# Weight tiles of three large matrices split between the SP and the POOL queue

## The chip, the cores and the metric

The kernel runs on the 8 cores of one Trainium2 chip. All cores run the same program on different data; they don't exchange anything. The metric is the device time of the slowest core in microseconds. The kernel before takes 419.86 us (median of 3 runs, 419.69 to 419.97).

## The reference

One layer of a streaming encoder on 256 tokens of width 2048, in float32:

```
h  = rmsnorm(x)
proj = h @ w_in                                  # 2048 x 2880: z_a (2048), c_q, c_kv, k_rope (832 together)
out_a = gmlp_mixer(z_a)                          # gelu, norm, masked 128x128 mix per head, gate
out_b = mla_mixer(c_q, c_kv, k_rope)             # w_uq, w_ukv, QK norm, rope, chunk-causal softmax attention
x  = x + concat(out_a, out_b) @ w_out            # 2048 x 2048
# PEER: product-key retrieval of experts that are one neuron each
q  = rmsnorm(x) @ w_q                            # 2048 x 2048, 8 heads x 2 halves x 128
s  = q . subkeys;  top 16 of each half, top 16 of the 256 sums -> 16 experts per token and head, softmax gate g
a  = gelu(u_tab[experts] . x)
x  = x + sum(g * a * v_tab[experts])             # rows of 2048 floats from two tables of 16384 rows
```

Each core owns 32 of the 256 tokens. It computes the latent projections (c_kv, k_rope) for all 256 tokens, the gating values v for 128 tokens, and everything else for its own 32.

## The kernel before, in words

**The ring.** All weights and all gathered expert rows pass through `ring`, 14 slots (`SLOTS`) of 128 partitions x 2048 floats, 1 MiB each. Tile n lies in slot n % 14. The order of the tiles is fixed: 8 of `w_lat` (0 to 7, 832 KiB each), 4 of `w_uq` (8 to 11, 768 KiB), 2 of `w_ukv` (12, 13), 16 of `w_z` (14 to 29, `Z0` = 14), 16 of `w_out` (30 to 45, `OUT0` = 30), 16 of `w_pq` (46 to 61, `Q0` = 46), and then from `G0` = 62 the gathers: 32 tiles of rows of the table u and 32 of the table v, alternating, 128 rows of 8 KiB each. Below, Z3 is the fourth tile of `w_z` (tile 17), and OUT and Q are used in the same way. Z0, OUT0 and Q0 are even, and so is 14: odd tiles always lie in odd slots.

**Who loads.** SP's program (`block.sync`) issues all the weight loads in this order on its hardware queue. `load(n, ...)` first waits on `freed(n - SLOTS)`, which for weights means that TensorE has used tile n - 14 (`w_used`, a counter that every weight tile raises by one), and raises `slot_in[n % 14]` on landing. Between them SP loads the constants, `ws` and `x_quad` (after Z15) and `subkeys` (1 MiB, after OUT15).

**Who uses.** TensorE (`block.tensor`) uses the tiles strictly in order; `slot(n)` waits for `landed(n)`. Its stages: the latents (tiles 0 to 7), norms and transposes, `w_uq`, then `w_ukv` in two passes (keys, values), `key_norms`, the 16 Z tiles with the pieces of the attention between them, the 16 OUT tiles (with the spatial mix after OUT3 and a transpose after OUT5), the second norm, and the 16 Q tiles.

**Retrieval.** Q0 to Q7 are the weights of heads 0 to 3 (half 0), Q8 to Q15 those of heads 4 to 7 (half 1). In the tensor program `turn_retrieval(0)` stands behind Q8, `key_scores(0)` behind Q9, and `spread_picks(0)` behind Q13; VectorE picks the top 16 between the last two (`top_keys`, `top_pairs`, `expert_of_pairs`). `spread_picks` gives the row numbers `idx`. For half 1 the same three steps follow Q15.

**Gathers.** POOL's program (`block.gpsimd`) prepares constants, rotates the shared key (L313 to L321, once ScalarE has written `ckv`), masks `ws` (L325), builds `pick_row` (L330), and then issues the 64 gathers on its software queue: each waits for `idx_ready` of its half, and for its slot. VectorE takes the product with a u tile (L660), TensorE adds up the v tiles (L943). After the last v tile the result is added and stored.

Of the kernel before, what the change touches and what calls it, by code (L numbers as in the profile page):

```python
# [57 lines left out]
SLOTS = 14  # L58
N_LAT, N_UQ, N_UKV, N_Z, N_OUT, N_Q = KD // 2, Q_RANK // P, KV_RANK // P, KD, KD, KD
# [3 lines left out]
Z0 = UKV0 + N_UKV  # L63
OUT0 = Z0 + N_Z
Q0 = OUT0 + N_OUT
G0 = Q0 + N_Q
# [4 lines left out]
OUT_ORDER = list(range(HEADS, KD)) + list(range(HEADS))  # L71
# [24 lines left out]
def build(nc, d, out):  # L96
    ctx = ExitStack()

    def sb(name, shape, dt=F32):
        return ctx.enter_context(nc.sbuf_tensor(name, shape, dt))  # L100

    def sem(name):
        return ctx.enter_context(nc.semaphore(name))

    with ctx:
        ring = sb("ring", [P, SLOTS, D])
# [86 lines left out]
        def const(name):  # L193
            return consts[:, CONSTS[name]]

        def pattern(name):
            return patterns[:, PATTERNS[name]]
# [4 lines left out]
        def gain_row(name):  # L202
            return gain_rows[:, GAIN_ROWS[name]]
# [12 lines left out]
            "idx_ready pick_row_set xb_ready dots acts coef_ready v_used y_ready y_sent dve_step pool_step").split()}  # L216
        xt_in = [sem(f"xt_in{c}") for c in range(4)]
        slot_in = [sem(f"slot_in{s}") for s in range(SLOTS)]
        side_in = [sem(f"side_in{s}") for s in range(SIDES)]
        rows_in = [sem(f"rows_in{s}") for s in range(SLOTS)]  # L220

        def landed(n):

            if n < G0:
                return slot_in[n % SLOTS], 16 * (n // SLOTS + 1)
            return rows_in[(n - G0) % SLOTS], 16 * ((n - G0) // SLOTS + 1)

        def freed(n):

            if n < G0:  # L230
                return S["w_used"], n + 1
            what, tile = GATHERS[n - G0]
            return (S["dots"] if what == "u" else S["v_used"]), tile + 1

        def counted(eng, s):

            count = [0]

            def step(ins):
                count[0] += 1  # L240
                ins.then_inc(s, 1)
                eng.wait_ge(s, count[0])
            return step
# [5 lines left out]
        def repeat(v, n):  # L249

            return v.unsqueeze(1).to_broadcast((P, n, v.shape[1]))
# [4 lines left out]
        @block.sync  # L256
        def _(sp):
            def load(n, src, width=D):
                if n >= SLOTS:

                    sp.wait_ge(*freed(n - SLOTS))
                sp.dma_start(ring[:, n % SLOTS, 0:width], src).then_inc(slot_in[n % SLOTS], 16)

            for n in range(N_LAT):
                if n < 4:
                    sp.dma_start(xt[:, 4 * n:4 * n + 4, :], d["xt"][:, 4 * n:4 * n + 4, :]).then_inc(xt_in[n], 16)
                if n == 0:
                    sp.dma_start(gains[:, :], d["gains"]).then_inc(S["gains_in"], 16)
                    sp.dma_start(quarter_rows[0:QUADS, :], d["quarter_rows"]).then_inc(S["quarter_rows_in"], 16)
                load(LAT0 + n, d["w_lat"][n], 2 * LAT)  # L270
                if n == 4:
                    sp.dma_start(consts[:, :], d["consts"]).then_inc(S["consts_in"], 16)
            for n in range(N_UQ):
                load(UQ0 + n, d["w_uq"][n], HEADS * QK)
            for n in range(N_UKV):
                load(UKV0 + n, d["w_ukv"][n])
            for n in range(N_Z):
                load(Z0 + n, d["w_z"][n])
            sp.dma_start(ws[:, :, :], d["ws"]).then_inc(S["ws_in"], 16)
            sp.dma_start(x_quad[:, :], d["x_quad"]).then_inc(S["x_quad_in"], 16)  # L280
            for n in range(N_OUT):
                load(OUT0 + n, d["w_out"][OUT_ORDER[n]])

            sp.wait_ge(S["w_used"], OUT0)
            sp.dma_start(subkeys, d["subkeys"]).then_inc(S["sub_in"], 16)
            for n in range(N_Q):
                load(Q0 + n, d["w_pq"][n])

            for side in range(SIDES):
                sp.wait_ge(S["y_ready"], side + 1)  # L290
                sp.dma_start(out[side], xn[:, side * SC:(side + 1) * SC]).then_inc(S["y_sent"], 16)
            sp.wait_ge(S["y_sent"], SIDES * 16)


        @block.gpsimd
        def _(pool):
            G = nc.gpsimd
            step = counted(pool, S["pool_step"])
            G.memset(krt[:, :], 0.0)
            G.memset(krsq[:, :], 0.0)  # L300
            G.memset(qrt[:, :, :], 0.0)
            G.memset(ones[:, :], 1.0).then_inc(S["zeros_set"], 1)
            step(G.memset(patterns[:, :], 0.0))
            step(G.affine_select(out=ident, in_=ident, compare_op=ALU.not_equal, fill=1.0, base=0, pattern=[[-1, P]], channel_multiplier=1))
            G.iota(pattern("count"), [[1, TOPK]], base=0, channel_multiplier=0, allow_small_or_imprecise_dtypes=True).then_inc(S["ident_set"], 1)


            pool.wait_ge(S["consts_in"], 16)
            pool.wait_ge(S["rows_set"], 2)
            pool.wait_ge(S["ckv_out"], 2)  # L310
            kr = ckv[:, :, KV_RANK:KVC]
            cos, sin = rope_k[:, :, 0, :], rope_k[:, :, 1, :]
            G.tensor_copy(kcat[:, :, ROPE:2 * ROPE], kr)  # L313
            step(G.tensor_tensor(krot[:, 4], kr, repeat(gain_row("kr"), NB), ALU.mult))
            first, second = krot[:, 4, :, 0:HR], krot[:, 4, :, HR:ROPE]
            G.tensor_tensor(krot[:, 0, :, 0:HR], first, cos, ALU.mult)
            G.tensor_tensor(krot[:, 1, :, 0:HR], second, sin, ALU.mult)
            G.tensor_tensor(krot[:, 2, :, 0:HR], first, sin, ALU.mult)
            step(G.tensor_tensor(krot[:, 3, :, 0:HR], second, cos, ALU.mult))
            G.tensor_tensor(kcat[:, :, 0:HR], krot[:, 0, :, 0:HR], krot[:, 1, :, 0:HR], ALU.subtract)  # L320
            G.tensor_tensor(kcat[:, :, HR:ROPE], krot[:, 2, :, 0:HR], krot[:, 3, :, 0:HR], ALU.add).then_inc(S["kcat_ready"], 1)  # L321


            pool.wait_ge(S["ws_in"], 16)
            G.tensor_tensor(ws[:, :, :], ws[:, :, :], repeat(const("causal"), HEADS), ALU.mult).then_inc(S["ws_masked"], 1)  # L325

            pool.wait_ge(S["patterns_set"], 1)

            pool.wait_ge(S["w_used"], OUT0)
            G.tensor_tensor(pick_row, pattern("parity").unsqueeze(2).unsqueeze(1).to_broadcast((P, PAIRS, 2, P // 2)),  # L330
                            pattern("pair_of").unsqueeze(2).unsqueeze(3).to_broadcast((P, PAIRS, 2, P // 2)), ALU.mult).then_inc(S["pick_row_set"], 1)

            for g, (what, tile) in enumerate(GATHERS):
                half, pair = divmod(tile, PAIRS)

                pool.wait_ge(S["idx_ready"], half + 1)

                pool.wait_ge(*freed(G0 + g - SLOTS))  # L338
                if (what, tile) == ("v", TILES - 1):
                    for side in range(SIDES):  # L340
                        G.indirect_dma_start(ring[:, (G0 + g) % SLOTS, side * D // SIDES:(side + 1) * D // SIDES], None,
                                             d["peer_v"].rearrange("e (a n) -> (e a) n", a=SIDES),
                                             bass.IndirectOffsetOnAxis(idx_last[:, side:side + 1], 0)).then_inc(side_in[side], 16)
                    continue
                G.indirect_dma_start(ring[:, (G0 + g) % SLOTS, :], None, d["peer_" + what],  # L345
                                     bass.IndirectOffsetOnAxis(idx[:, half, pair:pair + 1], 0)).then_inc(rows_in[g % SLOTS], 16)
# [97 lines left out]
        def _(dve):  # L444
# [211 lines left out]
            for n in range(TILES):  # L656
                use = USE_OF["u", n]
                dve.wait_ge(*landed(use))
                dve.wait_ge(S["xb_ready"], n + 1)
                V.tensor_tensor_reduce(junk, ring[:, use % SLOTS, :], psum[:, 4:8, :].rearrange("p b n -> p (b n)"),  # L660
                                       1.0, 0.0, ALU.mult, ALU.add, dot[:, n:n + 1]).then_inc(S["dots"], 1)

                dve.wait_ge(S["dots"], n + 1)
                coefficients(n)
# [7 lines left out]
        def _(pe):  # L672
# [12 lines left out]
            def slot(n):  # L685
                pe.wait_ge(*landed(n))
                return ring[:, n % SLOTS, :]
# [347 lines left out]
```

## Time and profile before

| | |
|---|---|
| time, 3 runs | 419.69, 419.86, 419.97 us |
| profiled execution | span 418.6 us on its slowest core, core 3; cores from 414.9 to 418.6 us |
| between span and median of the runs | 1.3 us |
| busy share: TensorE, VectorE, POOL, ScalarE | 66%, 36%, 17%, 9% |
| HBM read | 133.32 MB, 319 GB/s over the span |

The profiled execution has no time of its own beside its span, so the span stands for it: it lies 1.3 us under the median of the runs, which counts what comes ahead of the first and behind the last instruction. The page gives busy shares by engine, then the span in 40 slices (10.5 us each), the DMA queues, and the chain of work that ended last. Of the shares none but the DMA's comes close to the whole span, so the reader should go to the slices and the chain first.

### The profile page before, as it was taken

The page shows a single profiled execution, that of the slowest core. Times are in us where ns is not written, and L with a number is a line of the kernel's source. Part 1 is how long each engine was busy: PE and PEld are TensorE (multiplying, and loading weights), DVE is VectorE, ACT ScalarE, POOL GpSimd, SP SyncE. Part 2 cuts the span into 40 slices and gives each one's busy share as a digit, 9 for nine tenths or more (in the row PEclk, how much of TensorE's full clock was granted, in tenths as well). Part 3 has the DMA queues.
Part 4 walks back from the last instruction along what each step waited for, and adds up shares of the span by engine and source line. Part 5 has one row for each costly group of instructions (what it writes and reads, how often), then busy time and mean ns, then how long its engine had stood idle before and what let it go on. Part 6 is the DMA issues. An engine that isn't in the chain of part 4 may idle for free. (4 is left out here: it accounts for less than half of the span.)

```text
span 418.6 us, 3606 instructions; the slowest of 8 cores (414.9 to 418.6 us)
## 1 busy us (share of the span) xinstructions
PE 277.5 (66%) x1439; PEld 88.8 (21%) x1439; DVE 151.8 (36%) x253; ACT 38.9 (9%) x91; POOL 70.5 (17%) x86
## 2 busy tenths in 40 slices
PE   3869699999985556457733864664664665564663
PEld 1435364463321002112211110110110110010110
DVE  2270333510032002802646574344334344424343
ACT  3220223121020001001011000000000000000000
POOL 1000200000030000000174343332322322330000
PEclk9989789997999555855555595566566555655575
DMA  7999999999999999999389999999999999999994
GB/s 192 307 329 332 337 346 338 328 335 336 335 333 341 338 336 326 334 333 341 145 242 323 337 341 333 333 346 330 337 332 327 342 339 340 333 333 321 346 332 178
DMA packets 19897, 133.82 MB, mean 320 GB/s; under 512 B 2340, under 2 KB 2852, under 8 KB 5288
## 3 DMA queue, kind: packets, MB, share of 16 engines
q1 hardware_dynamic: 10520, 66.47, 47.8%
q0 software_dynamic: 9360, 67.11, 47.6%
q8 instruction: 11, 0.18, 0.2%
q14 instruction: 6, 0.05, 0.0%
HBM read 133.32 MB, written 0.26 MB: 319 GB/s over the span
## 5 line engine op out<-in xcount | busy, mean ns | idle before, releaser
L660 DVE CUSTOM_DVE_ANT_0 sq<-ring,psum 128x2048 f32<-128x2048 f32 x32 | 73.2, 2287 | 91.4 <-PE psum L927 86.4
L943 PE MATMUL psum<-ring,coef 128*32 128x512 f32 x248 | 55.6, 983 | 70.3 <-DMA ring<-in_peer_v,idx 67.1
L927 PE MATMUL psum<-xt,ht 96*128 96x512 bf16 x128 | 56.7, 595 | 7.3 <-DVE dot L660 7.3
L345 POOL DMA_INDIRECT ring<-in_peer_u,idx x32 | 30.5, 953 | 156.3 <-DVE idx L642 83.1
L682 PE MATMUL psum<-ring,xt 128*32 128x256 f32 x256 | 28.0, 584 | 14.9 <-DMA ring<-in_w_pq 14.9
L345 POOL DMA_INDIRECT ring<-in_peer_v,idx x31 | 29.0, 936 | 30.8 <-PE psum L943 20.8
L819 PE MATMUL psum<-ring,ht 128*128 128x512 f32 x64 | 33.8, 652 | 0.0
L682 PE MATMUL psum<-ring,mixt 128*32 128x512 f32 x128 | 22.3, 799 | 11.8 <-DMA ring<-in_w_out 11.7
L927 PEld LDWEIGHTS psum<-xt,ht 96*128 96x128 bf16 x128 | 13.6, 128 | 70.9 <-issue 52.4
L943 PEld LDWEIGHTS psum<-ring,coef 128*32 128x32 f32 x248 | 6.7, 132 | 95.2 <-issue 80.7
L704 PE MATMUL psum<-ring,ht 128*128 128x320 f32 x64 | 24.0, 502 | 0.0
L440 ACT ACTIVATE dot_act<-dot 128x1 f32<-128x1 f32 x32 | 6.5, 203 | 183.0 <-DVE dot L660 183.0
L682 PE MATMUL psum<-ring,ht 128*32 128x128 f32 (+1 forms) x256 | 18.1, 356 | 6.8 <-DMA ring<-in_w_lat 6.8
L456 DVE CUSTOM_DVE_ANT_0 sq<-sq 128x1024 f32<-128x1024 f32 x1 | 3.5, 3490 | 36.4 <-ACT sq L411 36.4
L682 PEld LDWEIGHTS psum<-ring,xt 128*32 128x32 f32 x256 | 9.1, 150 | 32.7 <-DMA ring<-in_w_pq 24.3
L819 PEld LDWEIGHTS psum<-ring,ht 128*128 128x128 f32 x64 | 11.6, 202 | 14.2 <-issue 14.2
L653 DVE TENSOR_SCALAR coef<-patterns,dot_act,gates 128x32 f32<-128x32 f32 x32 | 9.6, 300 | 11.0 <-DVE dot L660 10.3
L704 PEld LDWEIGHTS psum<-ring,ht 128*128 128x128 f32 x64 | 11.9, 207 | 6.7 <-issue 4.6
L568 DVE TENSOR_TENSOR x<-psum,x_quad 128x512 f32<-128x512 f32 x1 | 0.7, 692 | 29.4 <-PE psum L682 29.4
L682 PEld LDWEIGHTS psum<-ring,ht 128*32 128x32 f32 x256 | 5.2, 112 | 28.8 <-issue 19.0
L476 DVE TENSOR_TENSOR ht<-xt,gains 128x1024 f32<-128x1024 f32 x4 | 4.9, 1226 | 15.3 <-DMA xt<-in_xt 15.0
L589 DVE MAX8 sv<-sq 128x8 f32<-128x128 f32 x4 | 1.0, 286 | 25.9 <-ACT sq L433 25.9
(193 smaller groups left out, 191.0 us busy)
## 6 DMA issues: line engine op xcount, KB each, us to landing
ring<-in_w_z SPq DMA_DIRECT2D x16, 1024.0 KB, 30.7
ring<-in_w_out SPq DMA_DIRECT2D x16, 1024.0 KB, 27.9
ring<-in_w_pq SPq DMA_DIRECT2D x16, 1024.0 KB, 34.7
ring<-in_w_lat SPq DMA_DIRECT2D x8, 832.0 KB, 19.9
ring<-in_w_uq SPq DMA_DIRECT2D x4, 768.0 KB, 27.8
xt<-in_xt SPq DMA_DIRECT2D x4, 512.0 KB, 13.0
ring<-in_w_ukv SPq DMA_DIRECT2D x2, 1024.0 KB, 27.0
ht<-in_subkeys SPq DMA_DIRECT2D x1, 1024.0 KB, 33.8
```

Source lines behind the costliest of these rows:

```text
L345: G.indirect_dma_start(ring[:, (G0 + g) % SLOTS, :], None, d["peer_" + what], bass.IndirectOffsetOnAxis(idx[:, half, pair:pair + 1], 0)).t ...
L440: A(dot_act[:, n:n + 1], dot[:, n:n + 1], ACT.Gelu_apprx_tanh).then_inc(S["acts"], 1)
L456: return V.tensor_tensor_reduce(junk_, x, x, 1.0, 0.0, ALU.mult, ALU.add, st[:, cols])
L476: V.tensor_tensor(ht[:, ks, :], xt[:, ks, :], over(gain("mix")[:, ks], SEQ), ALU.mult).then_inc(S["ht_done"], 1)
L589: ins = V.max(sv[:, a, 0:8], sc[:, a, :])
L653: V.tensor_scalar(coef[:, n % 2, :], patterns[:, a:a + T], dot_act[:, n:n + 1], gates[:, half, pair:pair + 1], ALU.mult, ALU.mult).then_in ...
L660: V.tensor_tensor_reduce(junk, ring[:, use % SLOTS, :], psum[:, 4:8, :].rearrange("p b n -> p (b n)"), 1.0, 0.0, ALU.mult, ALU.add, dot[:, ...
L682: ins = MM(psum[T * j:T * (j + 1), b, 0:width], stationary, moving[:, j * width:(j + 1) * width], start=first, stop=last)
L704: ins = MM(bank[1 + b][:, 0:KVC], ht[:, k, b * P:(b + 1) * P], w[:, a * LAT + Q_RANK:(a + 1) * LAT], start=k == 0, stop=k == KD - 1)
L819: MM(bank[4 + m], ht[:, k, 0:P], w[:, GW + m * QC:GW + (m + 1) * QC], start=k == 0, stop=k == KD - 1)
L927: ins = MM(bank[4 + j], pick_row[0:PARTS * T, n % PAIRS].rearrange("p a n -> p (a n)"), x_rows[0:PARTS * T, QC * j:QC * (j + 1)], start=Tr ...
L943: ins = MM(psum[T * j:T * (j + 1), 2, :], coef[:, n % 2, :], w[:, :, j, :], start=n == 0, stop=n == TILES - 2)
```

## The change

Of `w_z`, `w_out` and `w_pq` SP loads the even tiles only (8 each). POOL loads the odd ones on its software queue, with semaphores `pool_in` of its own. They stand in POOL's program at these places: Z1, Z3, Z5, Z7 ahead of the rotation of the shared key; Z9 to Z15 and OUT1 to OUT9 ahead of the wait for `ws`; OUT11, OUT13, OUT15 behind it; Q1 to Q15 behind `pick_row` and ahead of the gathers. The waits for free slots are the same as before, tile by tile.

```diff
 def landed(n):
+    if Z0 <= n < G0 and n % 2:
+        return pool_in[n % SLOTS], 16 * (n // SLOTS)
     if n < G0:
         return slot_in[n % SLOTS], 16 * (n // SLOTS + 1)
...
 # SP
-            for n in range(N_Z):
+            for n in range(0, N_Z, 2):
                 load(Z0 + n, d["w_z"][n])
...
-            for n in range(N_OUT):
+            for n in range(0, N_OUT, 2):
                 load(OUT0 + n, d["w_out"][OUT_ORDER[n]])
...
-            for n in range(N_Q):
+            for n in range(0, N_Q, 2):
                 load(Q0 + n, d["w_pq"][n])
...
 # POOL
+            def load(n, src):
+                pool.wait_ge(*freed(n - SLOTS))
+                G.dma_start(ring[:, n % SLOTS, :], src).then_inc(pool_in[n % SLOTS], 16)
+
+            for n in range(1, 8, 2):
+                load(Z0 + n, d["w_z"][n])
             pool.wait_ge(S["consts_in"], 16)
...
+            for n in range(9, N_Z, 2):
+                load(Z0 + n, d["w_z"][n])
+            for n in range(1, 10, 2):
+                load(OUT0 + n, d["w_out"][OUT_ORDER[n]])
             pool.wait_ge(S["ws_in"], 16)
             G.tensor_tensor(ws[:, :, :], ws[:, :, :], repeat(const("causal"), HEADS), ALU.mult).then_inc(S["ws_masked"], 1)
+            for n in range(11, N_OUT, 2):
+                load(OUT0 + n, d["w_out"][OUT_ORDER[n]])
...
             G.tensor_tensor(pick_row, ...)
+            for n in range(1, N_Q, 2):
+                load(Q0 + n, d["w_pq"][n])
```

## Rows read from the trace of the kernel before

**Rows 1.** The page's 40 slices: DMA share in tenths, GB/s.
```profile
DMA  7999999999999999999389999999999999999994
GB/s 192 307 329 332 337 346 338 328 335 336 335 333 341 338 336 326 334 333 341 145 242 323 337 341 333 333 346 330 337 332 327 342 339 340 333 333 321 346 332 178
```

**Rows 2.** The page's DMA queues: packets, MB, share of 16 engines' span.
```profile
q1 hardware_dynamic: 10520, 66.47, 47.8%
q0 software_dynamic: 9360, 67.11, 47.6%
```

**Rows 3.** The chain that ended last; start us, us, what.
```profile
326.60 41.10 DMA ring<-in_peer_v,idx
...
370.57 40.73 DMA ring<-in_peer_v,idx
...
415.99 0.42 DVE xn L669
```

**Rows 4.** Windows: stretch, its us, busy us by engine, TensorE clock, DMA share, GB/s.
```profile
140.00:150.00 10.00, 5.80 (x24) 0.60 (x24) 0.00 (x0) 0.00 (x0) 0.00 (x0) 0.50 1.00 338
...
200.00:205.00 5.00, 3.01 (x31) 0.98 (x28) 4.69 (x17) 0.31 (x2) 0.00 (x0) 0.50 0.51 195
205.00:210.00 5.00, 4.83 (x43) 2.12 (x36) 0.93 (x7) 0.00 (x0) 1.84 (x2) 0.50 0.07 29
...
300.00:400.00 100.00, 57.21 (x192) 10.50 (x192) 41.54 (x48) 3.25 (x16) 23.45 (x26) 0.57 0.99 334
```

**Rows 5.** Timeline of the retrieval; start us, us, engine, line, operation, idle before it.
```profile
192.57 1.94 PE L682 MATMUL psum<-ring,xt 128*32 128x256 f32 x16 [0.50 <-DMA ring<-in_w_pq]
194.28 1.08 PE L889 MATMUL psum<-ht,xt 128*32 128x128 f32 x16
...
204.36 1.93 PE L682 MATMUL psum<-ring,xt 128*32 128x256 f32 x16 [0.53 <-DMA ring<-in_w_pq]
206.23 1.04 PE L899 MATMUL psum<-patterns,picks 128*128 128x16 f32 x4
...
209.30 1.93 PE L682 MATMUL psum<-ring,xt 128*32 128x256 f32 x16 [0.17 <-DMA ring<-in_w_pq]
```

**Rows 6.** Timeline of POOL.
```profile
46.80 0.29 POOL L313 COPY kcat<-ckv 128x128 f32<-128x128 f32 x1 [44.10 <-ACT ckv L369]
...
104.77 0.72 POOL L325 TENSOR_TENSOR ws<-ws,consts 128x256 f32<-128x256 f32 x1 [54.93 <-DMA ws<-in_ws]
121.24 3.60 POOL L330 TENSOR_TENSOR ht<-patterns 128x2048 bf16<-128x2048 f32 x1 [15.75 <-PE psum L682]
207.89 1.15 POOL L345 DMA_INDIRECT ring<-in_peer_u,idx  x1 [83.05 <-DVE idx L642]
209.31 0.94 POOL L345 DMA_INDIRECT ring<-in_peer_u,idx  x1 [0.27 <-PE psum L682]
```

**Rows 7.** Timeline of TensorE, latents to keys: starts of tiles 2, 4, 6, the end, `w_uq`, `w_ukv`.
```profile
20.06 0.43 PE L682 MATMUL psum<-ring,ht 128*32 128x128 f32 x8
...
31.49 0.43 PE L682 MATMUL psum<-ring,ht 128*32 128x128 f32 x8
...
38.01 0.43 PE L682 MATMUL psum<-ring,ht 128*32 128x128 f32 x8
...
44.44 0.50 PE L712 MATMUL psum<-ones,sq_sum 128*128 128x1 f32 x4
...
55.83 4.45 PE L746 MATMUL psum<-ckvt,ring 128*128 128x256 f32 x19
```

**Rows 8.** The page's DMA issues: tile, count, KB each, us from issue to landing.
```profile
ring<-in_w_out SPq DMA_DIRECT2D x16, 1024.0 KB, 27.9
...
ring<-in_w_ukv SPq DMA_DIRECT2D x2, 1024.0 KB, 27.0
```

**Rows 9.** Timelines of SP (the `w_ukv` issues) and of TensorE (OUT8, OUT9, OUT15).
```profile
24.23 3.06 SPq L262 DMA_DIRECT2D ring<-in_w_ukv  x2
...
134.67 1.06 PE L682 MATMUL psum<-ring,mixt 128*32 128x512 f32 x8 [2.44 <-DMA ring<-in_w_out]
137.52 1.93 PE L682 MATMUL psum<-ring,mixt 128*32 128x512 f32 x8 [1.79 <-DMA ring<-in_w_out]
...
156.62 1.93 PE L682 MATMUL psum<-ring,mixt 128*32 128x512 f32 x8 [1.50 <-DMA ring<-in_w_out]
```

**Rows 10.** Waits: engine, line, waited for; us in total, times, longest.
```profile
PE psum L682 <- DMA ring<-in_w_out: 11.7, 8, 2.4
...
SPq L262 <- PE psum L757: 9.6, 1, 9.6
```

More of the change, by code:

```diff
@@ L218, in build @@
         slot_in = [sem(f"slot_in{s}") for s in range(SLOTS)]
+        pool_in = [sem(f"pool_in{s}") for s in range(SLOTS)]
         side_in = [sem(f"side_in{s}") for s in range(SIDES)]
```

## The prediction

> **What bounds the kernel now.** I read the 40 slices first [rows 1]: the DMA share is 9 tenths or more from the second slice to the last but one, but for two slices at about 200 to 215 us. So the 16 DMA engines are the bound of two long stretches, and what lies between is a hole. The queues come next [rows 2]: the two stretches are of equal size, 66.5 MB of weights on the hardware queue and 67.1 MB of gathers on the software queue, and each costs the engines the same (47.8% and 47.6% of the span). The windows say that the rate is the same too: 338 GB/s among the weights, 334 among the gathers [rows 4]. One tile of 1.0486 MB at 336 GB/s is 3.12 us. The chain of waits [rows 3] ends in transfers that are 41 us from issue to landing, that is 13 tiles in line: from the first gather on, the end is set by the sum of bytes. What sets the time is therefore the moment at which the gathers begin, and nothing in the weight phase counts unless it moves that.
>
> The hole is the place to look at. DMA share falls to 0.51 in 200 to 205 us and to 0.07 in 205 to 210 [rows 4], since the weights are in and POOL gets its first row numbers only at 207.89 [rows 6]. Two things come together there [rows 5]. Half 0's scores need Q9 used (started 192.57); 194.28 L889, then ScalarE and VectorE, and the picks are ready shortly before L899 at 206.23: the way from the start of Q9 to the first gather is 207.89 - 192.57 = 15.3 us. And L899 stands behind Q13 in TensorE's order, which ends at 206.3. Both gates open within 1 us of each other, so a delay of either goes one for one into the start of the gathers, and into the end.
>
> **What the change removes.** SP issues 24 of 48 tiles less. SP's issuing is no cost now: its queue is always ahead, 27.9 us for an OUT tile or 9 tiles in line [rows 8]. Gain 0. Nor does the number of bytes change. If the software queue moved a tile at another rate than the hardware queue, 24 tiles would feel it; the two rates of rows 4 differ by 1.2% (338 to 334), so the 24 x 3.12 = 75 us could change by 0 to +0.9 us. Slices differ by more than that, so I take 0.
>
> **What it adds on POOL.** 24 issues. The nearest row is an indirect issue, 0.94 us [rows 6], so 23 us in all, in stretches in which POOL stands idle (44.10, 54.93, 15.75 and 83.05 us ahead of its works in rows 6). All POOL's loads wait on `w_used`. Z7 needs tile 7 used; `ckv`, for which the key rotation waits at 46.80, needs that as well, so the rotation isn't held: at most 1 us for the issue. The mask of `ws` now stands behind OUT9 (Z11 used, well ahead of OUT3, which needs it): 0. Q15's load needs Q1 used, some 40 us ahead of the first gather: 0. If POOL were late anywhere it would be the odd tiles that come late; that is a rival below.
>
> **What it moves: the order of arrival.** Before, one queue delivers tile after tile; TensorE always gets the next tile that it needs. Now two queues are served side by side. POOL can issue Z1, Z3, Z5, Z7 as soon as tiles 1, 3, 5, 7 are used: at about 20.0, 31.4, 38.0 and 44.2 us [rows 7], while SP still has the latents, `w_uq` and `w_ukv` in line (it issued `w_ukv` at 24.23 to 27.29, landing 27.0 us later, 51 to 54 us [rows 8, 9]). With equal shares each of POOL's four tiles delays what is behind it on SP by 3.12 us: `w_ukv` lands 12.5 us later, 64 to 66 us, and its use at 55.83 [rows 7] moves to about 65, 9 us later. The whole Z stage follows. Those 9 us are given back: TensorE waits for OUT tiles from 134.67 on, 11.7 us in 8 waits [rows 9, 10], and the waits for Q tiles come on top. So the early delay doesn't reach the end, if DMA isn't starved by it. It might be, a little: SP already waits 9.6 us for the slot of `w_ukv` before [rows 10]; 9 tiles in line are 28 us of cover, of which 9.6 + 9 are then used up. Price 0 to 3 us; I take 0.
>
> What does reach the end is the lead that remains. From some 60 us the odd queue is ahead, with four tiles landed that TensorE doesn't need yet. From OUT8 to Q15, TensorE takes tiles at the pace of arrival; the lagging (even) queue sets this pace, and with both queues full each gets half, so the lead isn't worked off; `subkeys`, still on SP, adds one tile to it. All tiles land by the same moment as before (bytes over rate, Q15 used at 209.30 [rows 5]), but Q8 and Q9 land later, by as many odd tiles of a later number as were served first. Only Q11, Q13 and Q15 can be in front of Q9's pair: the bounds are 0 and 3 tiles, 0 and 9.4 us. (If it is the odd queue that lags, Q10, Q12 and Q14 take their place, with the same bounds.) I take 2 tiles: four are there at 60 us and subkeys makes five, but the late TensorE frees no slots for POOL in the Z stage, which lets SP catch up part. 2 x 3.12 = 6.2 us. Scores of half 0 then come 6.2 us later, L899 at 212.5, the first gather at 214.1. Q13 lands before that, since everything has landed by 209: that gate no longer decides. Half 1 follows VectorE's work for half 0 by as much, while the gathers of half 0 (16 pairs) keep the DMA busy for 100 us: no further cost.
>
> **The sum.** Span 418.6 + 6.2 = 424.8, and with the 1.3 us around it 426.1. Against the median directly: 419.86 + 6.2 = 426.1 us.
>
> On how the engines share, the Trainium skill says in "DMA: Bandwidth & Descriptors", Queues, rings and completion order, that an engine takes turns between the queues for which it has work, packet by packet. The packets of both queues are 8 KiB rows here, and no run of before has both queues full, so nothing shows it yet; by that rule the shares are equal and the sum stays as it is. The same page, Issuing engines are not separate DMA queues, says that issuing from several engines saves only issue time; the trace agrees as far as it goes, with 338 and 334 GB/s for the one queue and the other.
>
> **Rivals.**
> (a) Forecast, lead of 1 to 3 tiles at Q9: 3 to 9.4 us more, 423 to 429. Chance 0.57.
> (b) The order hardly changes: TensorE's late frees throttle POOL until both queues run in step, lead under half a tile (under 0.8 us), 419.9 to 420.6. For it: both need the same slots. Against: the four early tiles. Chance 0.12.
> (c) Worse: the lead is at its full 3 tiles and either DMA is starved in the Z stage (up to 3 us) or TensorE, idle up to 9 us more ahead of it, gets the lower clock there. Or POOL doesn't do what the diff says, being held up by its other waits, so that odd tiles come last. 9.4 + 3 = 12.4 or more, 430 to 434. For it: 9.6 us of slot wait already. Against: 9 tiles in line. Chance 0.15.
> (d) Faster. The engines don't end together now: share 0.51 in 200 to 205 and 0.07 after it [rows 4], 2.9 us of full work spread over 10 us, so the slowest engine's last tile comes some 3 to 5 us behind the mean. If two queues even this out, or keep an engine's pipe fuller, every Q tile lands that much earlier, and with no lead that is 415 to 417. It decides from where the gain in landing exceeds the delay by order. For it: no row says what makes the engines uneven. Against: equal rates of both queues [rows 4] at a share of 1.00, so there is nothing idle to fill. Chance 0.16.
>
> A change of 0.2% (0.8 us) is about what the measurement can tell. Faster 0.16; same 0.10 (most of b); slower 0.74. The likeliest case's own range is 423 to 429. With all of them, 8 in 10: low 417.0 (takes in the weaker part of d), high 432.
>
> **What would show it.** In the profile after: (1) q0 carries 24 tiles more, 92 MB, q1 41 MB. (2) `w_ukv` is used (L746) at about 65 us instead of 55.83; the Z stage is later by as much; from OUT15 on nothing of that is left. (3) In the Q stage TensorE takes tiles in pairs, waiting on even tiles and hardly on odd ones; Q9 starts at about 199, the last Q tile still near 209. (4) First L345 at about 214; DMA share near 0 from 206 to 214. (5) From the first gather to the end the same 210.7 us as before. Wrong it would be if Q9 starts at 193 or earlier, if the weight phase runs at a rate other than 333 to 341 GB/s, or if the length of the gather phase changes.

## The result, and the profile after

The changed kernel takes 424.27 us (median of 4 runs, 423.62 to 425.38), the kernel before 419.92: 1.0104 times as long, 95% interval 1.0082 to 1.0125. That is 4.4 us more where 6.2 were forecast. The profiled execution has a span of 422.6 us on core 5 (before: 418.6 us on core 3). Some runs fall into a slower state of the chip; where a kernel below has one, its median counts all runs, its ratio the fast ones only.

The page after, its slices and its queues, as in [rows 1, 2]:

```profile
span 422.6 us, 3606 instructions; the slowest of 8 cores (415.5 to 422.6 us)
DMA  7999999989999999999689999999999999999993
GB/s 199 308 318 335 331 336 341 334 257 310 334 285 302 350 337 340 343 344 339 237 232 311 327 337 337 334 339 333 336 332 332 332 332 340 337 341 323 334 340 155
q0 software_dynamic: 12816, 92.28, 64.8%
q1 hardware_dynamic: 7064, 41.31, 30.0%
```

The queues carry what the diff says. The hole at 200 to 220 us is there as before and has not grown: slices 20 and 21 move 237 and 232 GB/s, where [rows 1] have 145 and 242. But there are new, shallower ones: slices 9, 10, 12 and 13 (84 to 137 us) move 257, 310, 285 and 302 GB/s instead of 333 to 341. In [rows 1] no slice of the weight phase after the third is under 326.

Windows of core 5 after, columns as in [rows 4]:

```profile
80.00:85.00 5.00, 5.00 (x13) 2.14 (x13) 2.96 (x11) 1.88 (x4) 0.00 (x0) 1.00 0.93 324
85.00:90.00 5.00, 5.00 (x40) 2.33 (x39) 0.65 (x1) 1.19 (x2) 0.53 (x1) 1.00 0.66 203
...
140.00:200.00 60.00, 36.72 (x338) 12.99 (x338) 19.45 (x31) 4.34 (x10) 7.36 (x9) 0.72 1.00 342
```

From 85 to 90 us the DMA share is 0.66 while TensorE is busy all the time. The DMA engines are starved of free slots, not of bandwidth. SP's waits after say for what:

```profile
SPq L265 <- PE psum L701: 85.0, 19, 13.8
SPq L265 <- PE psum L776: 29.2, 1, 29.2
```

L776 is the second pass over `w_ukv`, which frees its first slot (L757 before). SP waited 9.6 us for it in [rows 10], now 29.2. The cause stands in TensorE's timeline (start us, us, engine, line, operation, idle before it), against 55.83 in [rows 7]:

```profile
70.17 6.29 PE L765 MATMUL psum<-ckvt,ring 128*128 128x256 f32 x14 [9.06 <-DMA ring<-in_w_ukv]
```

The retrieval, as in [rows 5], VectorE's last work on the picks and its wait behind it, and POOL's first gather, as in [rows 6]:

```profile
194.78 1.53 PE L701 MATMUL psum<-ring,xt 128*32 128x256 f32 x16
196.14 0.61 PE L908 MATMUL psum<-ht,xt 128*32 128x128 f32 x16
198.61 1.93 PE L701 MATMUL psum<-ring,xt 128*32 128x256 f32 x32 [1.86 <-DMA ring<-in_w_pq]
205.18 3.64 PE L701 MATMUL psum<-ring,xt 128*32 128x256 f32 x32 [4.64 <-DMA ring<-in_w_pq]
208.75 0.93 PE L918 MATMUL psum<-patterns,picks 128*128 128x16 f32 x4
...
206.72 0.29 DVE L656 TENSOR_TENSOR picks<-gate,patterns 128x128 f32<-128x128 f32 x1
209.71 0.23 DVE L660 TENSOR_SCALAR idx_last<-psum 128x1 uint32<-128x1 f32 x2 [2.70 <-PE psum L918]
...
210.29 1.02 POOL L364 DMA_INDIRECT ring<-in_peer_u,idx  x1 [37.23 <-DVE idx L661]
```

Tiles now come in pairs ("x32" is two tiles in one piece), and the waits stand ahead of a pair. On core 5 the first gather starts at 210.29 instead of 206.23, 4.1 us later. Over the eight cores the starts are later by 2.8 us in the mean (206.0 to 208.8), and from there to the end of the span it takes 210.5 us before and 210.7 after: in the mean the gather phase is unchanged and the loss lies ahead of it. The metric is the slowest core, whose span grows by 4.0 us, 1 us more than the mean of the spans: the cores lie further apart after the change.

Two gates stand ahead of the first gather: VectorE must have the picks of half 0 (they hang on Q9), and TensorE must have used Q13, behind which L918 stands. On core 5 Q9 starts at 194.78 where the prediction had 199, and the picks are ready at 207.01, but L918 starts at 208.75, right behind Q13, and VectorE waits for it. It is so on all eight cores: the picks are ready at 206.1 us in the mean and Q13 ends at 207.3 (before: 203.0 and 204.4). So the arrival of Q12 and Q13, a pair for which TensorE waited 4.64 us here, sets the start of the gathers.

How far the odd tiles lead can be read from the page's DMA issues after (tile, queue, count, KB, us to landing):

```profile
ring<-in_w_out SPq DMA_DIRECT2D x8, 1024.0 KB, 12.6
ring<-in_w_out POOLq DMA_DIRECT2D x8, 1024.0 KB, 13.5
ring<-in_w_pq SPq DMA_DIRECT2D x8, 1024.0 KB, 36.9
ring<-in_w_pq POOLq DMA_DIRECT2D x8, 1024.0 KB, 33.4
ring<-in_w_ukv SPq DMA_DIRECT2D x2, 1024.0 KB, 40.5
```

Both queues wait for slots that come free in turn, so they issue at nearly the same moments, and I read the difference of their landing times as the lead: next to nothing in the OUT stage, 3.5 us or about one tile in the Q stage, where I took two. `w_ukv` needs 40.5 us instead of 27.0 [rows 8].

### The profile page after: what moved, and what is told of

It reads as the page before. It is cut to its first block and busy times, and to the rows that moved or that the text cites. A ratio compares the mean times of both kernels' runs of the same rounds, so it can differ in the third digit from the quotient of the medians.

```text
span 422.6 us, 3606 instructions; the slowest of 8 cores (415.5 to 422.6 us)
## 1 busy us (share of the span) xinstructions
PE 269.4 (64%) x1439; PEld 90.6 (21%) x1439; DVE 152.0 (36%) x253; ACT 38.9 (9%) x91; POOL 83.8 (20%) x110
## 5 line engine op out<-in xcount | busy, mean ns | idle before, releaser
L364 POOL DMA_INDIRECT ring<-in_peer_v,idx x31 | 29.2, 944 | 30.5 <-PE psum L962 23.7
L701 PE MATMUL psum<-ring,xt 128*32 128x256 f32 x256 | 23.6, 530 | 17.4 <-DMA ring<-in_w_pq 17.4
L313 POOL DMA_DIRECT2D ring<-in_w_z x8 | 4.5, 563 | 83.5 <-PE psum L723 42.8
L701 PE MATMUL psum<-ring,mixt 128*32 128x512 f32 x128 | 16.9, 667 | 3.4 <-DMA ring<-in_w_out 3.4
L765 PE MATMUL psum<-ckvt,ring 128*128 128x256 f32 x32 | 10.3, 497 | 9.1 <-DMA ring<-in_w_ukv 9.1
L475 DVE CUSTOM_DVE_ANT_0 sq<-sq 128x1024 f32<-128x1024 f32 x1 | 1.2, 1226 | 34.8 <-ACT sq L430 34.8
L313 POOL DMA_DIRECT2D ring<-in_w_out x8 | 4.3, 536 | 39.2 <-PE psum L701 39.2
## 6 DMA issues: line engine op xcount, KB each, us to landing
ring<-in_w_out SPq DMA_DIRECT2D x8, 1024.0 KB, 12.6
ring<-in_w_out POOLq DMA_DIRECT2D x8, 1024.0 KB, 13.5
```

The source lines that it names most:

```text
L313: G.dma_start(ring[:, n % SLOTS, :], src).then_inc(pool_in[n % SLOTS], 16)
L475: return V.tensor_tensor_reduce(junk_, x, x, 1.0, 0.0, ALU.mult, ALU.add, st[:, cols])
L701: ins = MM(psum[T * j:T * (j + 1), b, 0:width], stationary, moving[:, j * width:(j + 1) * width], start=first, stop=last)
L765: ins = MM(bank[m % 2][:, (h % 2) * SEQ:(h % 2 + 1) * SEQ], w_kv[k][:, h, 0:NOPE], ckvt[:, k, :], start=k == 0, stop=k == N_UKV - 1)
```

## The experiments

Twelve kernels ran, four at a time, each four on one chip beside the kernel before, which took 414.3 us on the first chip, 419.6 on the second and 414.5 on the third. Only the ratios are compared between chips. Two theories stood against each other: the slots (S: `w_ukv` late, TensorE frees late, DMA dry in the Z stage) and the order (O: the lead of one queue at Q8 and Q9).

**One part alone: Z.** OUT and Q go back to SP.

```diff
-            for n in range(0, N_OUT, 2):
+            for n in range(N_OUT):
...
-            for n in range(0, N_Q, 2):
+            for n in range(N_Q):
```

> Only the odd Z tiles are loaded by POOL; OUT and Q are on SP alone, in order, as before. Theory S (slots): the change costs time because POOL's four early Z tiles push w_ukv back by some 15 us, TensorE then frees slots late, and DMA runs dry in the Z stage (about 5 us lost between 80 and 130 us); the Q stage's order plays a small part. It expects nearly the whole loss here: 422.5 to 425 us, L746's counterpart used near 68 to 70 us, GB/s under 320 in some slices between 80 and 130 us. Theory O (order): the loss is the odd tiles' lead at Q8 and Q9. It expects no loss here, 419.5 to 420.7 us, since Q comes in order.

Measured 415.95 us, ratio 1.0031 (1.0014 to 1.0048): 1.3 us. `w_ukv` is used at 66.4 us in the mean of the cores and DMA moves 304 and 311 GB/s in 80 to 100 and 100 to 120 us, quite as S says; but it costs 1.3 us, not 4. Both theories miss, S by more.

**The other parts: OUT and Q.** Z goes back to SP, the split of OUT and Q stays.

> The odd OUT and Q tiles are loaded by POOL; all Z tiles by SP, in order, as before. Theory S: w_ukv lands as before, no dry DMA in the Z stage, and what is left is the price of the order alone, within 1 us: 419.5 to 421 us. Theory O: a lead builds up in the OUT and Q stages and costs one to three tiles: 423 to 429 us.

Measured 423.00 us, ratio 1.0207 (1.0181 to 1.0233): 8.6 us, within O's range. Nothing is dry (332 GB/s or more in each 20 us up to 180). So order costs without any help from the Z stage. It is twice what the whole change cost on the chip of the result, but chips differ: the whole change costs 2.32% on another (below). Its landing times:

```profile
ring<-in_w_out SPq DMA_DIRECT2D x8, 1024.0 KB, 42.0
ring<-in_w_out POOLq DMA_DIRECT2D x8, 1024.0 KB, 13.9
ring<-in_w_pq SPq DMA_DIRECT2D x8, 1024.0 KB, 41.8
ring<-in_w_pq POOLq DMA_DIRECT2D x8, 1024.0 KB, 16.2
```

From issue to landing POOL's tiles take 26 to 28 us less than SP's. Without the late `w_ukv` SP's line is full, POOL joins it from the side, and nothing empties SP's line again.

**Q alone.** Only the odd Q tiles on POOL.

> Only the odd Q tiles are loaded by POOL. Theory S: 419.5 to 420.7 us, like before. Theory O: Q's own lead, one tile or more (POOL's loads don't stand behind subkeys and the OUT tiles that SP still has in line, so the odd Q tiles may lead by three): 423 to 429 us.

Measured 429.37 us, ratio 1.0240 (1.0211 to 1.0269): 10.1 us, just over O's range. Landing times and TensorE's OUT tiles in it:

```profile
ring<-in_w_pq POOLq DMA_DIRECT2D x8, 1024.0 KB, 11.9
ring<-in_w_pq SPq DMA_DIRECT2D x8, 1024.0 KB, 46.8
```

```profile
131.53 1.07 PE L696 MATMUL psum<-ring,mixt 128*32 128x512 f32 x8 [1.69 <-DMA ring<-in_w_out]
137.63 1.93 PE L696 MATMUL psum<-ring,mixt 128*32 128x512 f32 x8 [5.03 <-DMA ring<-in_w_out]
143.98 1.93 PE L696 MATMUL psum<-ring,mixt 128*32 128x512 f32 x8 [4.42 <-DMA ring<-in_w_out]
...
162.82 1.94 PE L696 MATMUL psum<-ring,mixt 128*32 128x512 f32 x8 [2.37 <-DMA ring<-in_w_out]
167.59 1.94 PE L696 MATMUL psum<-ring,mixt 128*32 128x512 f32 x8 [2.83 <-DMA ring<-in_w_out]
171.95 1.93 PE L696 MATMUL psum<-ring,mixt 128*32 128x512 f32 x8 [2.42 <-DMA ring<-in_w_out]
```

OUT tiles, all on SP here, come 6.2 us apart at first, which is twice 3.12, and 4.6 us at the end; over these nine tiles it is 5.1 us, instead of the 3.1 of [rows 9]. For every two OUT tiles that TensorE uses, one odd slot comes free and POOL fetches a Q tile that nobody needs yet: once this is the steady state, three tiles are moved for two used, 1.5 x 3.12 = 4.7 us. The first Q tile is used at 181.2 us in the mean instead of 164.5.

The Trainium skill ("DMA: Bandwidth & Descriptors", Queues, rings and completion order) has each engine take turns between the queues for which it has work. Both figures fit that: 6.2 us is what is left to SP while POOL has a line of its own; later POOL asks for one tile in three, less than a turn in two, and SP gets what remains, a tile in 4.6 us. Here the picks decide, not Q13: on all eight cores L913, which spreads them, waits 4.8 to 6.8 us for VectorE. TensorE waits for the picks on every core of the kernel above and the next one too.

**The lead by itself, in one queue.**

```diff
-            for n in range(N_Q):
+            for n in list(range(8)) + [11, 13, 15, 8, 9, 10, 12, 14]:
                 load(Q0 + n, d["w_pq"][n])
```

> One queue as before, but SP issues Q11, Q13 and Q15 ahead of Q8: the full lead of three tiles that the prediction took as its bound, by itself. If a lead at Q8 and Q9 is paid one for one (the prediction's working), half 0's scores come 9.4 us later, the first gather too, and the time is 428 to 430 us. If the way from Q9 to the gathers has cover that hides part of it, less: each microsecond of cover takes one off. Theory S says nothing here beyond the price of a lead if there is one.

Measured 427.97 us, ratio 1.0211 (1.0184 to 1.0239): 8.9 us for three tiles (9.4 by the working). No second queue, no POOL: the order alone does it. On core 6 the wait stands where it was put, ahead of Q8, and TensorE then waits for the picks:

```profile
196.06 1.93 PE L682 MATMUL psum<-ring,xt 128*32 128x256 f32 x16 [10.07 <-DMA ring<-in_w_pq]
...
212.24 0.62 PE L899 MATMUL psum<-patterns,picks 128*128 128x16 f32 x4 [3.48 <-DVE picks L637]
...
213.49 1.15 POOL L345 DMA_INDIRECT ring<-in_peer_u,idx  x1 [89.65 <-DVE idx L642]
```

**The lead taken out of the changed kernel.** Z and OUT split, all Q tiles on SP; beside it the changed kernel once more on that chip.

> The changed kernel once more, so that it stands beside the others on one chip: 1.0082 to 1.0125 times the kernel before, near 424 us on a chip on which that takes 419.9.

> The changed kernel, but all Q tiles are loaded by SP, in order; Z and OUT are split. The Q tiles' order is the only difference to the changed kernel. Theory O (what is left of the lead, about one tile by the landing times of the changed kernel's Q tiles, 33.4 us on POOL and 36.9 on SP, is paid at half 0's scores): 2.5 to 3.5 us less than the changed kernel, that is 1.002 to 1.005 times the kernel before. Theory S (the loss is made in the Z stage): the same time as the changed kernel.

Measured: the changed kernel 423.90 us, ratio 1.0232 (1.0206 to 1.0258); with Q in order 420.42, ratio 1.0158 (1.014 to 1.0176). The difference, 0.0074 or 3.1 us, is what the expectation gave for one tile. But on this chip the change costs 9.6 us, not 4.4, and 6.5 of them are there with Q in order, where 1.002 to 1.005 was expected. The windows show where. Two cores of one run of the kernel with Q in order, core 0 and then core 2:

```profile
106.00:116.00 10.00, 10.00 (x47) 6.28 (x46) 0.00 (x0) 1.77 (x3) 0.53 (x1) 0.68 0.73 260
116.00:126.00 10.00, 10.00 (x37) 3.08 (x36) 0.00 (x0) 0.00 (x0) 0.53 (x1) 0.73 0.62 174
126.00:136.00 10.00, 10.00 (x46) 3.14 (x46) 0.00 (x0) 0.00 (x0) 1.79 (x3) 0.81 0.97 324
```

```profile
106.00:116.00 10.00, 10.00 (x47) 3.39 (x40) 0.00 (x0) 0.00 (x0) 1.05 (x2) 0.92 1.00 357
116.00:126.00 10.00, 10.00 (x50) 3.34 (x48) 0.00 (x0) 0.00 (x0) 1.85 (x3) 1.00 1.00 346
126.00:136.00 10.00, 7.04 (x54) 2.03 (x52) 4.50 (x5) 3.12 (x5) 4.67 (x3) 1.00 0.98 332
```

Core 0 is granted 0.68 to 0.81 of the clock in its Z stage, is busy throughout, frees slots late, and its DMA falls to 174 GB/s. Core 2 is granted 0.92 to 1.00 and never runs dry. Their first gathers start at 211.21 and 198.59 us. Up to 180 us core 0 has moved 4.1 MB less (310 GB/s against 333), 12.3 us at 336 GB/s, and it starts 12.6 us later.

The clock is not all of it, since core 0 also used `w_ukv` 5 us later (67.67 and 62.72). Two cores that used it together, core 3 (67.44) and then core 6 (67.18), differ by the clock:

```profile
80.00:100.00 20.00, 20.00 (x131) 8.37 (x129) 8.30 (x16) 5.18 (x10) 1.58 (x3) 1.00 0.95 303
100.00:120.00 20.00, 20.00 (x108) 9.59 (x108) 0.33 (x1) 2.26 (x3) 1.58 (x3) 0.91 0.95 314
```

```profile
80.00:100.00 20.00, 20.00 (x117) 8.26 (x116) 5.86 (x9) 4.08 (x6) 1.06 (x2) 0.81 0.90 290
100.00:120.00 20.00, 20.00 (x87) 9.84 (x86) 2.46 (x6) 3.36 (x7) 1.06 (x2) 0.71 0.69 235
```

Their first gathers start at 204.60 and 210.04 us: 5.4 us go with the clock, and what remains of the 12.6 would be the lateness of `w_ukv`. Once `w_ukv` is late, the Z stage hangs on TensorE, and the slot wait costs between nothing and some 10 us by how late and by how slow the core is. S holds after all, with a price that depends on this; the kernel's time is that of the slowest core. These are cores of one execution, not an edit of the clock alone.

**`w_ukv` late without POOL.** One queue, Z1, Z3, Z5, Z7 issued ahead of `w_ukv`.

```diff
+            for n in (1, 3, 5, 7):
+                load(Z0 + n, d["w_z"][n])
             for n in range(N_UKV):
                 load(UKV0 + n, d["w_ukv"][n])
-            for n in range(N_Z):
+            for n in [0, 2, 4, 6] + list(range(8, N_Z)):
```

> No POOL queue at all: SP loads everything as before, but issues Z1, Z3, Z5 and Z7 ahead of w_ukv, and the other Z tiles behind it. Theory S: w_ukv lands 10 to 15 us later as in the changed kernel, with one queue, and DMA runs dry in the Z stage in the same way: 422 to 426 us. Theory O, or any theory by which the software queue itself or the turns between two queues cost the time: 419.5 to 421 us, as one queue serves the Q tiles in order.

Measured 412.86 us, ratio 0.9969 (0.9953 to 0.9984): 1.3 us less than before. S's number fell here. `w_ukv` is used at 62.8 us in the mean, 11 us later than in the two kernels of this chip that leave it alone (51.8 and 52.0, the next one and that of OUT and Q) but 4 us earlier than with Z split, and DMA is hardly dry: 332, 328 and 340 GB/s in the three stretches from 80 to 140 us (318, 311 and 320 after the change). So a lateness of 11 us is covered on this chip, more than the 9 that the prediction took as covered. Why the time falls below that of before isn't settled.

**POOL's loads late.** The whole change, but Z1 waits until `w_ukv` has landed.

```diff
+            pool.wait_ge(slot_in[(UKV0 + 1) % SLOTS], 16)
+            for n in range(1, N_Z, 2):
+                load(Z0 + n, d["w_z"][n])
```

> The whole change, all odd tiles on POOL, but POOL's first load (Z1) waits until w_ukv has landed, so that nothing of the early stages on SP is pushed back. Theory S: w_ukv is used at 53 to 56 us again, DMA doesn't run dry, 419.5 to 421 us. Theory O: SP's even tiles now lead at first, but two queues still serve out of order: 422 us or more. If POOL's loads then come too late for TensorE at Z1, the Z stage starts later by up to 5 us and part of S's loss stays.

Measured 418.65 us, ratio 1.0102 (1.0079 to 1.0126): 4.2 us. `w_ukv` is used at 51.8 us and nothing is dry up to 180 us (333 GB/s or more), so S's number falls and O's holds. The landing times of Q are 46.6 us on SP and 36.3 on POOL, a lead of 10 us, and 4.2 us reach the end. It is half the cost of OUT and Q alone, on the same chip: with Z split too, SP's line is shorter when POOL's begins. This and the z-and-out kernel bracket the matter: each of the two costs is there without the other.

**Dry DMA by itself.** Before, with SP at most 11 tiles ahead from Z12 to OUT15.

```diff
-                    sp.wait_ge(*freed(n - SLOTS))
+                    sp.wait_ge(*freed(n - (11 if Z0 + 12 <= n < Q0 else SLOTS)))
```

> The kernel before, but from Z12 to OUT15 SP keeps only 11 tiles ahead of TensorE instead of 14, so that the DMA engines that are ahead run dry now and then, as in the kernels with a late w_ukv, with nothing moved in the order. Theory C (catch up): what runs dry are the engines that are ahead, the slowest engine goes on, and as a tile has landed only when its slowest engine is done, the lost bytes cost little or nothing: 0.995 to 1.002 times before, with GB/s of 280 to 325 in some slices. Theory L (lost bytes count): each 1.05 MB not moved costs 3.1 us, 1.005 to 1.015 times before.

Measured 414.77 us, ratio 1.0009 (0.9995 to 1.0022): no change that can be told. Yet on its core 1:

```profile
96.00:106.00 10.00, 10.00 (x39) 4.73 (x38) 0.00 (x0) 1.67 (x2) 0.72 (x1) 0.60 0.72 217
```

2.8 us of DMA work are missing in this stretch alone. On that core it is not free: its first gather starts at 204.62 us, the latest of the eight, and that of core 3, which is hardly dry, at 198.14. Yet the kernel's time is that of before. Theory C, that the DMA engines ahead run dry and the slowest, which decides when a tile has landed, goes on, would let a small loss vanish in the mean. Fitting isn't showing: the profile doesn't tell the 16 engines apart, and there is no trace of before on this chip, so C remains argued. What can be measured is where the engines stand idle (mean of the cores, added up from windows of DMA share):

| kernel | chip | idle, 20 to 185 us | idle, 185 us to first gather |
|---|---|---|---|
| before | result | 0.4 us | 3.4 us |
| changed | result | 2.3 | 3.3 |
| OUT and Q split | first | 0.4 | 10.6 |
| Z split | first | 3.2 | 0.4 |
| POOL late | first | 0.6 | 6.5 |
| Q split | second | 0.6 | 11.4 |
| lead in one queue | second | 0.3 | 9.8 |
| changed | third | 6.8 | 1.9 |
| Z and OUT split | third | 6.7 | 0.5 |
| 11 tiles ahead | third | 1.4 | 0.2 |

A wrong order makes the hole ahead of the gathers larger; late slots make the weight phase dry. And where the weight phase is dry and Q in order, the hole of 3.4 us is gone. So it seems to be a reserve (seems, since before has no trace on these three chips): the first 3 us or so of dry DMA cost little (Z split, 11 tiles ahead), and what goes beyond is paid (core 0 above).

**The gate ahead of the gathers, one tile earlier.** Before, with turn, scores and picks of half 0 ahead of Q8, behind Q8 and behind Q12.

```diff
+            turn_retrieval(0)
             for n in range(N_Q // 2, N_Q):
                 query_tile(n)
                 if n == N_Q // 2:
-                    turn_retrieval(0)
-                if n == N_Q // 2 + 1:
                     key_scores(0)
-                if n == N_Q - 3:
+                if n == N_Q - 4:
                     spread_picks(0)
```

> The kernel before with half 0's three steps one tile earlier in TensorE's order: turn_retrieval(0) ahead of Q8, key_scores(0) behind Q8, spread_picks(0) behind Q12. If the start of the gathers sets the end one for one, and both gates stand where the prediction puts them, the first gather comes 2.5 to 3.1 us earlier and the time is 416.8 to 417.6 us. If the end is set otherwise (bytes alone), 419.5 to 420.3 us.

Measured 416.48 us, ratio 0.9924 (0.9901 to 0.9947): 3.2 us less, one tile's time. It is faster than both kernels and confirms that the start of the gathers sets the end. On all eight cores L899 starts right behind the tile ahead of it, now Q12.

```profile
200.84 1.93 PE L682 MATMUL psum<-ring,xt 128*32 128x256 f32 x16 [2.16 <-DMA ring<-in_w_pq]
202.70 1.03 PE L899 MATMUL psum<-patterns,picks 128*128 128x16 f32 x4
...
204.37 1.15 POOL L345 DMA_INDIRECT ring<-in_peer_u,idx  x1 [82.42 <-DVE idx L642]
```

**The same edit on the changed kernel.**

> The changed kernel with the same three steps one tile earlier. With Q tiles arriving in pairs (Q8 and Q9 together), moving the scores from behind Q9 to behind Q8 gains little at that gate, TensorE's 1.9 us for a tile: 1 to 2.5 us less than the changed kernel, 422 to 423.3 us. If tiles arrived singly it would gain 3.1 us, 421.2 us.

Measured 421.86 us, ratio 1.0061 (1.0037 to 1.0085), 0.43 points under the 1.0104 of another chip: 1.8 us, in the range given for tiles in pairs, though with these intervals and two chips it decides little.

**Two gains together.** One queue, `w_ukv` late, retrieval early.

> One queue, w_ukv issued behind Z1, Z3, Z5 and Z7 (0.9969 by itself), and half 0's retrieval one tile earlier in TensorE's order (0.9924 by itself). If both gains move the first gather and add up: 0.988 to 0.991 times the kernel before. If they are the same gain, 0.992.

Measured 415.05 us, ratio 1.0014 (1.0002 to 1.0027): neither number. This is the third chip, with granted clocks near 0.81 in the Z stage; DMA moves 262 GB/s in 100 to 120 us in the mean of the cores (328 in the same order of loads on the first chip), and OUT0 starts at 139.7 us instead of 129.8. It looks as if the late `w_ukv` was affordable on one chip and ate the other edit's gain on this one, but neither edit ran alone on this chip.

## Why the prediction was right, and where it wasn't

- **The bound, and the start of the gathers as what sets the end,** held. Two phases full of DMA, a hole between, and the start of the gathers paid one for one: the phase behind it is 210.5 us long before and 210.7 after (means of the cores), and the retrieval one tile earlier gave 3.2 us back.
- **What is removed, and POOL's issues**, at nothing: held. A direct issue took POOL 0.53 to 0.75 us, and the rate of the weight phase didn't change where both queues were full (342 GB/s in 140 to 200 us on core 5, 334 before on core 3). Rival (d) is out. The Trainium skill ("DMA: Bandwidth & Descriptors", Issuing engines are not separate DMA queues) says the same of several issuing engines, and these rows agree.
- **Which gate decides**: missed. The prediction had Q9 at 199, everything landed by 209 and a hole from 206 to 214, so that "that gate", Q13, "no longer decides". Q9 came at 194.78 on core 5, 3.3 us later in the mean instead of 6.2, Q13 decides on all eight cores, and the hole is no larger than before. Only Q15 of the odd tiles can be ahead of the pair of Q12 and Q13, so at this gate a lead costs one tile at most. The gate of the prediction decides where the lead is large: Q alone, OUT and Q, and the three tiles in one queue.
- **`w_ukv` 12.5 us later**: it was 13.5 by landing time. But its use was forecast 9 us later and is 14.1 us later (53.7 to 67.8 us in the mean of the cores), and of the 28 us of cover 9.6 + 9 were to be used up, where SP waited 29.2 us.
- **The lead, 2 tiles and 6.2 us**: the term that was mis-sized. Its price per tile was right (three tiles, 8.9 us against 9.4), but the lead is about one tile: 3.5 us by landing times, 3.1 us when it is taken out, on another chip. What I let count too little is the mechanism of rival (b): in the Z stage both queues run empty for want of slots and restart together, 12.6 and 13.5 us to landing. Where nothing empties them, the cost is at the bound of 9.4 us or a little over it (8.6 and 10.1 us with Z in order).
- **Dry DMA at 0, bounds 0 to 3 us**: mis-sized the other way. The prediction's own sign of being wrong, a weight phase at another rate than 333 to 341 GB/s, is there: four slices move 257 to 310. On the third chip it is 6.5 us, beyond my bound. For the 4.4 us of the result I can only estimate: less the 3.1 of the lead they leave 1.3, which is also what the Z split alone costs on the first chip, but these are three chips. The traces of the result don't divide it: by 180 us the changed kernel has moved 0.96 MB less in the mean (57.65 against 58.61), 2.9 us at 336 GB/s, as much as the whole delay of the first gather, while the hole is unchanged. If a dry Z stage alone would have closed the hole, as in the table, the order keeps it open; if not, the order costs little here. No kernel with only Q in order ran on that chip, so the split of the 4.4 us stays open. I took 9 tiles in line as cover, but TensorE's own pace in the Z stage, and the clock that it is granted, wasn't in the working.

The forecast of 6.2 us came near 4.4 in part by luck: one term was twice too large and another was left out; on the chip where the change costs 9.6 us the same terms would have missed. The direction, and that it is paid by a later first gather, didn't depend on that.

## What to carry to other kernels

Where DMA is full, a second queue brings no bytes, but it gives up the order: it fetches what is needed later at the cost of what is needed now, as soon as it has slots and the first queue has a line. Compare the times to landing of the two queues; the difference is the lead, and each tile of it costs a tile's time at the next point that needs all tiles up to a given one, as far as later tiles exist that can be in front there. Work this out for every gate: with a small lead another one may decide than with a large lead. And a ring's free slots cover lateness of the consumer only as far as its own pace allows, so a change that uses the cover up should be timed on more than one chip.

## What the runs showed that I had not expected

The same two programs differ by 1.04% on one chip and by 2.32% on another, where the kernel before is the faster one (414.5 against 419.9 us). Within one run, two cores that used `w_ukv` at the same time, but were granted 0.81 and 1.00 in 80 to 100 us, start their gathers 5.4 us apart. And a line shortened to 11 tiles leaves the DMA engines idle for 1.4 us in the mean of the cores, with no change in the kernel's time that can be told; the hole ahead of the gathers is nearly gone there.
